# Leftover product tiles placed in eighths instead of quarters inside the prompt attention

### What is the reference?

```python
u = rms_norm(x, norm_w) @ w_in                     # 1024 -> 6144 columns
qd, kd, vd, gd, qs, ks, vs, gs, ga, gb = split(u)
# diff attention, 4 heads, two maps, chunk mask, blocks of 128 queries
s = einsum('bqhmd,bkhmd->mbhqk', qd, kd) * HEAD_DIM ** -0.5
p = softmax(where(mask, s, NEG_INF)); o_da = (p[0] - lam * p[1]) @ vd
# stick-breaking attention, 8 heads, blocks of 128 queries
z = einsum('bqhd,bkhd->bhqk', qs, ks) * HEAD_DIM ** -0.5
after = exclusive reversed cumsum of log_sigmoid(-z)
o_sb = exp(log_sigmoid(z) + after) @ vs
x = x + merge(sigmoid(ga), sigmoid(gb), o_da, o_sb) @ w_out
```

### What does the change do?

A product token of the late tiles names one eighth (3 matmuls) instead of a quarter (6), and `FILL` counts eighths. In quarters: the scores of item 1 have 1 instead of 2, those of items 2 and 3 have 1 instead of none, those of items 4 and 5 have half of one instead of none, items 12 to 14 have one and a half instead of 2, and the last values half instead of 1; the sum per head stays 16 quarters.

```diff
-FILL = {("scores", 0, 0): 1, ("scores", 1, 0): 2, ("slice_t", 1, 0, 0): 1, ("scores", 8, 0): 1,
-        ("prob_t", 9, 1, 0): 1, ("prob_t", 10, 1, 0): 1, ("prob_t", 11, 1, 0): 1, ("prob_t", 12, 1, 0): 2,
-        ("prob_t", 13, 1, 0): 2, ("prob_t", 14, 1, 0): 2, ("prob_t", 15, 0, 0): 1, ("values", 15): 1}
+FILL = {("scores", 0, 0): 2, ("scores", 1, 0): 2, ("scores", 2, 0): 2, ("scores", 3, 0): 2, ("scores", 4, 0): 1,
+        ("scores", 5, 0): 1, ("slice_t", 1, 0, 0): 2, ("scores", 8, 0): 2,
+        ("prob_t", 9, 1, 0): 2, ("prob_t", 10, 1, 0): 2, ("prob_t", 11, 1, 0): 2, ("prob_t", 12, 1, 0): 3,
+        ("prob_t", 13, 1, 0): 3, ("prob_t", 14, 1, 0): 3, ("prob_t", 15, 0, 0): 2, ("values", 15): 1}
...
-    late = [token for pos, _, token in plan if pos >= TILES_ALONE]
+    late = []
+    for pos, _, token in plan:
+        if pos >= TILES_ALONE:
+            late += [(*token, kk) for kk in range(2)] if token[0] == "mm" else [token]
...
-            quarters = FILL.get(step[:4] if step[0] in ("slice_t", "prob_t") else step, 0)
-            while late and (quarters or late[0][0] != "mm"):
+            eighths = FILL.get(step[:4] if step[0] in ("slice_t", "prob_t") else step, 0)
+            while late and (eighths or late[0][0] != "mm"):
                 token = late.pop(0)
-                quarters -= token[0] == "mm"
+                eighths -= token[0] == "mm"
...
-                        p = token[2]
+                        p, parts = token[2], token[3:] or (0, 1)
...
-                        if p == 0 and n > TILES_ALONE:
+                        if p == 0 and n > TILES_ALONE and 0 in parts:
...
-                        for kk in range(2):
+                        for kk in parts:
...
-                        if i == NT - 1 and p < WP - 1:
+                        if 1 not in parts:
+                            pass
+                        elif i == NT - 1 and p < WP - 1:
```

### What does the profiler show before the change?

One profiled execution on the slowest core, in us unless ns is written; L12 is line 12 of the kernel. 1 busy time (PEld: TensorE's weight loads), 2 busy tenths in 40 slices (PEclk: granted clock), 3 DMA queues, 4 the chain that ended last, 5 costly groups with the idle time before them and its releaser, 6 DMA issues. The chain is left out here.

```text
span 2950.5 us, 50496 instructions
## 1 busy us (share of the span) xinstructions
PE 2682.6 (91%) x21040; PEld 2052.4 (70%) x21040; DVE 1593.2 (54%) x2127; ACT 898.5 (30%) x1633; POOL 235.9 (8%) x516
## 2 busy tenths in 40 slices
PE   6989999999999899789969899999999998996998
PEld 5766777767666666568757667777676666765787
DVE  5634445535376676554356344455353766665553
ACT  3122223222354444321031222232223444443211
POOL 0011111001010011000000011110100100110000
PEclk9999999999999899889979999999999999997999
DMA  4377887767412111443243778877674121114442
GB/s 154 140 283 278 306 310 270 276 220 281 159 44 62 48 44 44 147 143 128 93 153 138 285 282 309 299 280 266 221 286 153 43 64 46 46 41 147 153 140 79
DMA packets 214458, 505.85 MB, mean 171 GB/s; under 512 B 39904, under 2 KB 110688, under 8 KB 181472
## 3 DMA queue, kind: packets, MB, share of 16 engines
q1 hardware_dynamic: 177376, 234.28, 23.9%
q0 software_dynamic: 36864, 268.45, 23.9%
HBM read 427.14 MB, written 75.50 MB: 170 GB/s over the span
## 5 line engine op out<-in xcount | busy, mean ns | idle before, releaser
L552 PE MATMUL A_acc<-A_w_hi,A_ht_hi 128*128 128x512 f32 x1728 | 727.7, 421 | 47.9 <-DVE A_w_lo L913 31.3
L552 PE MATMUL A_acc<-A_w_hi,A_ht_lo 128*128 128x512 f32 x1728 | 686.8, 397 | 0.0
L552 PE MATMUL A_acc<-A_w_lo,A_ht_hi 128*128 128x512 f32 x1728 | 686.2, 397 | 0.0
L552 PEld LDWEIGHTS A_acc<-A_w_hi,A_ht_hi 128*128 128x128 f32 x1728 | 332.6, 192 | 138.9 <-DVE A_w_lo L913 35.5
L552 PEld LDWEIGHTS A_acc<-A_w_hi,A_ht_lo 128*128 128x128 f32 x1728 | 330.9, 191 | 74.9
L552 PEld LDWEIGHTS A_acc<-A_w_lo,A_ht_hi 128*128 128x128 f32 x1728 | 332.8, 193 | 56.5
L928 DVE STREAM_TRANSPOSE A_kt<-A_kt 128x2048 f32<-128x2048 f32 x128 | 293.0, 2302 | 84.0 <-DMA A_kt<-in_cache_da_k 70.7
L518 PEld LDWEIGHTS A_ov<-A_kt,A_probs 128*128 128x128 f32 x1728 | 219.5, 204 | 71.2 <-issue 53.2
L518 PE MATMUL A_ov<-A_kt,A_probs 128*128 128x64 f32 (+1 forms) x1728 | 240.0, 294 | 10.1 <-issue 5.5
L497 PE MATMUL A_csc<-A_kt 64*128 64x512 f32 (+3 forms) x768 | 215.4, 558 | 24.1 <-ACT A_v L660 24.1
L913 DVE TENSOR_TENSOR A_w_lo<-A_w_raw,A_w_hi 128x1024 fp32r<-128x1024 f32 x96 | 116.0, 1216 | 175.1 <-ACT A_w_hi L698 174.8
(11 more groups left out here) (138 smaller groups left out, 3398.0 us busy)
## 6 DMA issues: line engine op xcount, KB each, us to landing
A_kt<-in_cache_da_k POOLq DMA_DIRECT2D x64, 1024.0 KB, 11.0
A_v<-in_cache_da_v POOLq DMA_DIRECT2D x64, 1024.0 KB, 5.7
A_kt<-in_cache_sb_k POOLq DMA_DIRECT2D x64, 1024.0 KB, 11.5
A_v<-in_cache_sb_v POOLq DMA_DIRECT2D x64, 1024.0 KB, 5.5
A_w_raw<-in_w_in SPq DMA_DIRECT2D x96, 512.0 KB, 5.2
tmp_gates<-A_stage SPq DMA_DIRECT2D x72, 256.0 KB, 2.1
D_gate<-tmp_gates SPq DMA_DIRECT2D x72, 256.0 KB, 3.5
D_w_raw<-in_w_merge SPq DMA_DIRECT2D x32, 512.0 KB, 5.8
```

The lines of the kernel that those rows point to most:

```text
L552: last = nc.tensor.matmul(acc[:, acc_bank(n), :], h[:, k, rows], w[:, slot, cols], start=(k == 0 and j == 0), stop=(k == KC - 1 and j == 2))
```

### How fast was the old version?

| | |
|---|---|
| profiled execution | 2952.31 us, span 2950.5 us |
| mean granted TensorE clock | 0.951 |
| PE busy | 2682.6 us (91%) |
| DVE busy | 1593.2 us (54%) |
| ACT busy | 898.5 us (30%) |
| POOL busy | 235.9 us (8%) |

### Did it help?

Run time went up by 0.68%.

The kernel after took 2970.28 us (median of 4, 2968.41 to 2972.46) against 2951.74 for the kernel before: ratio 1.0068, 95% interval 1.0056 to 1.0080. It is slower by 0.68%; the two medians alone differ by 18.5 us, 0.63%. The profiled execution took 2972.46 us, span 2970.7 us, mean granted clock 0.954.

The account below looks back on a forecast made before the run. No single engine was taken to set the prompt stage's pace: scores wait for exponentials, these for maxima. Terms -15 - 2.5 - 2 + 6 + 12 - 8 + 4 = -5.5 us gave 2947 us, range 2928 to 2970.

Parts of the forecast that it names:

- The step that failed: Late items 12 to 14 of each head: each loses an eighth, so TensorE idles longer; no wait for an evacuation priced.
- Half clock in items 3 and 4: Early scores of each head: fills in idle gaps keep TensorE's clock up, saving 1.9 us a head, 15 us in all.
- Fills larger than the gaps: Before the scores of items 2 and 3: two eighths outlast the idle gaps by 0.34 and 0.44 us, costing 6 us.
- Table loads between the exponentials: At item 3's scores: the first filled tile's Sigmoid evacuation brings loads there and back, 1.5 us a head, costing 12 us.
- The load and evacuation gone from the slice transposes: Between the slice transposes: a table load and an evacuation disappear, about 1 us a head, saving 8 us.
- the load back at item 8: At item 8 of each head: the table load returns, half hidden, costing 4 us.
- The two small gains: Item 1: a quarter less saves 2.5 us, head 1 alone; last values: an eighth less saves 0.3 a head, 2 us.
- Half clock at the ends of heads 1 and 3: Head ends: clock could fall as in head 2, 10 us in four heads; with early fall kept, 2972 us; slower 0.28.

### Why was the prediction wrong?

The forecast was 2947 us, 5.5 us faster, within 2928 to 2970. It came out at 2970.28, slower by 0.68%, just beyond the range. The early part of the forecast held in sum: items 1 to 8 had -3.5 us in it and gave -8.7. A term was missing at the late end: items 11, 13 and 15 lost 30.6.

**What decided the time.** The step that failed was to see in items 12 to 14 only that each loses an eighth, and to follow the evacuation of the first filled tile alone; the wait that the third tile makes was put at nothing without a reason. Counted in eighths, the fills of a head reach 23 at item 12 and 26 at item 13; a tile has 8, so the third ends with the first of item 13's three, and the next starts with the second. All late tiles share one PSUM bank. ScalarE gets to the evacuation only after the sigmoids of item 14 and a copy: in head 1 the products were done at 867.2 us and the evacuation began at 869.62. TensorE stood there 3.06 us, and the transposes behind the fill stood too, though their bank was free with the copy; they began 2.9 us after that copy's start, where 0.75 is enough without the boundary. Over eight heads TensorE waited 26.6 us for the evacuation, against none before, and item 13 grew by 23.7 us, more than the whole loss of 18.5. Of that, some 15 us (an estimate) are the delay: with the same wait at full clock, in the run with plain copies for evacuations, item 13 took 11.76 us against 9.88 before. The rest goes with a fall of TensorE to half clock during the wait or just behind it, in all eight heads (item 13's granted clock 0.75 to 0.87, against 1.00 before). In the old plan that tile ended with the last product of item 13's fill, and the next one began an item later. With the same evacuation in the same place, but the two eighths behind it moved on to item 14, item 13 gave back 24.4 us and the kernel took 2935.45 us, 0.42% less than the kernel before; with the boundary between the tiles moved to the end of item 12's fill it gave back 25.4 and the kernel took 2953.76, for item 15 lost 7.8 at half clock. The old plan with one quarter moved from item 14 to item 10, which puts a boundary inside item 13's fill, got the same kind of wait, 19.6 us, and took 2989.54; there the moved quarter and the clock at the ends of the heads cost as well.

The Trainium skill, "PSUM — Partial Sum Buffer", section "Engine vs sequencer instructions", says that matmuls start and complete in program order. The trace agrees: the transposes started at 872.03 us, after the last product of the fill (871.61).

**Half clock in items 3 and 4, put at 15 us.** Right in kind, too large. One of the eight heads before had no such fall, and its intervals show the cost: the outputs of items 1 and 2 came after 3.57 and 4.07 us against 4.10 and 4.98, 1.44 a head and 10 us in seven heads. After the change it is gone in seven heads; in the first it came an item later.

**Fills larger than the gaps, put at 6 us.** They cost nothing: item 1's interval is 3.56 us in all heads, that of the undisturbed head, and so is item 2's once the table loads are out (4.07 us).

**Table loads between the exponentials, put at 12 us.** Right, a little large. With the late tiles evacuated by a plain copy (their sigmoid left out) and no load, item 2's interval fell from 5.24 to 4.07 us, 9.3 us over eight heads. The Trainium skill, "ScalarE: Activation LUTs", section "What ACT_TABLE_LOAD costs", gives 1283 ns for a load and 1380 ns for a drain with it. The load agrees (1.28 us); the exponential began 0.01 us after the end of the second load (807.37 us), and the first load (804.00 us) began 0.02 us after the activation ahead of it, so no run here shows the drain.

**The load and evacuation gone from the slice transposes, put at -8 us, and the load back at item 8, +4.** The first measured -8.6, of which 1.6 us is a fall of the clock that one head had before (item 6 took 10.55 us there and 8.97 in the others); the other 7.0 are 0.9 a head. The second did not come: item 7's interval changed by 0.03 us a head and item 8's not at all.

**The two small gains, put at -2.5 us (a quarter less at item 1, in the first heads) and -2 us (an eighth less at the last values).** Neither was shown by itself. The first output of layer 0 came 0.5 us earlier; from the last output of a head to the first of the next the time fell by 0.05 to 0.09 us, where 0.3 was forecast, and across the merge between the layers by 1.7 us.

**Half clock at the ends of heads 1 and 3, named as the way to a slower kernel.** It came in head 1 of both layers and in head 3 of the first, but no longer reached item 15 in head 4 of either, and item 15 grew by 1.5 us net. It was a real risk and not the cause. Its price was also read from the wrong item: the values of item 14 take 5.83 instead of 3.31 us at half clock, but VectorE's scans cover that, and the time is lost in item 15 (before, 6.53 us in the heads at full clock and 9.6 to 10.1 in those that fell).

**Not thought of besides:** the split of weights that follows the products in the list moved from item 12 to item 11 of head 2 and held up VectorE's copy there, 2.74 us in each layer, 5.4 in all; about 1 us a layer (an estimate) came back in item 13, which the next split left.

### What carries over to other kernels?

When filler work is moved, count where each accumulating tile ends: a boundary inside one fill makes the next product wait for the evacuation, and everything behind it in the engine's order waits too. Put the boundary at the end of a fill, and see what stands ahead of the evacuation in the other engine's list. Price the wait with the clock behind it: here the delay was 1.88 us a head, and with half clock item 13 lost 2.8 us and more. Whatever rides along in the list, here the weight splits and the evacuations' tables, moves with the filler and is costed at its new place.

### What did the runs show of the hardware beyond that?

The clock at the end of a head went with the filler behind item 14. With five eighths there (and one behind item 13) no head was at half clock in items 14 and 15, and item 15 took 6.29 us in all eight; with four, in the kernel before, four fell (9.6 to 10.1 us); with three, in the kernel after, five (8.3 to 9.9 us); with two, all eight (8.3 to 10.1, and 9.2 to 10.3 with one quarter of the old plan). In head 1 the granted clock was 1.00, with five eighths behind item 14, after a stretch of 11.82 us with TensorE busy for 10.73, and 0.50, with two, after one as long with 8.72; the longest idle time of TensorE was 2.66 us in the first stretch and 2.34 in the second, so the longer wait was not the one that the fall followed. The amount behind item 14 was not changed by itself, so which of the neighbouring fills counts most stays open.
